# Buffers of 512 bytes or more placed at multiples of 512 bytes, small ones at the other end, one unit matrix shared

**Trace summary.** How to read it: one execution, slowest core, us unless ns; L and a number is a source line. 1 busy time by engine, 2 the same in 40 slices (tenths; PEclk the granted TensorE clock), 3 DMA queues, 4 the chain that set the end, 5 groups by cost and what they waited for, 6 DMA issues and landing times. The chain is left out here.

```text
span 2560.2 us, 30962 instructions
## 1 busy us (share of the span) xinstructions
PE 2355.1 (92%) x12028; PEld 1964.3 (77%) x12028; DVE 1614.4 (63%) x2306; ACT 1082.3 (42%) x1490; POOL 112.3 (4%) x185
## 2 busy tenths in 40 slices
PE   7999879999997989999999989987999999989997
PEld 6888667877786878777777767875778888867875
DVE  5664745558972536679996964646934555557764
ACT  4444554444444545543334632223552222234443
POOL 0000010010000010000001000010010000010000
PEclk9999999999999999999999999899999999989998
DMA  7666347566776558565556523258683322367753
GB/s 226 187 191 183 96 143 271 192 218 214 273 275 217 168 174 304 190 239 197 190 172 213 179 82 123 83 185 296 222 300 120 103 91 83 101 242 237 259 180 119
DMA packets 224610, 482.58 MB, mean 188 GB/s; under 512 B 15136, under 2 KB 53648, under 8 KB 219728
## 3 DMA queue, kind: packets, MB, share of 16 engines
q1 hardware_dynamic: 202368, 374.45, 44.7%
q0 software_dynamic: 22096, 106.15, 11.3%
HBM read 423.15 MB, written 57.40 MB: 188 GB/s over the span
## 5 line engine op out<-in xcount | busy, mean ns | idle before, releaser
L156 DVE TENSOR_TENSOR mm_lo<-mm_raw,mm_hi 128x1024 fp32r<-128x1024 f32 (+4 forms) x672 | 792.7, 1186 | 550.7 <-ACT mm_hi L149 541.7
L149 ACT CAST mm_hi<-mm_raw 128x1024 fp32r<-128x1024 f32 (+4 forms) x672 | 681.7, 1019 | 857.4 <-PE mm_acc L239 808.4
L239 PE MATMUL mm_acc<-mm_hi,mm_aT_hi 128*128 128x512 f32 (+5 forms) x2208 | 882.2, 400 | 70.4 <-DVE mm_lo L156 31.0
L239 PE MATMUL mm_acc<-mm_hi,mm_aT_lo 128*128 128x512 f32 (+5 forms) x2208 | 854.2, 387 | 0.0
L239 PE MATMUL mm_acc<-mm_lo,mm_aT_hi 128*128 128x512 f32 (+5 forms) x2208 | 853.2, 386 | 0.0
L239 PEld LDWEIGHTS mm_acc<-mm_hi,mm_aT_hi 128*128 128x128 f32 x2208 | 423.1, 192 | 165.6 <-DVE mm_lo L156 43.7
L239 PEld LDWEIGHTS mm_acc<-mm_hi,mm_aT_lo 128*128 128x128 f32 x2208 | 422.0, 191 | 77.7
L239 PEld LDWEIGHTS mm_acc<-mm_lo,mm_aT_hi 128*128 128x128 f32 x2208 | 423.5, 192 | 67.2 <-issue 1.0
L239 PE MATMUL mm_acc<-mm_hi,in_yT_hi 128*128 128x512 f32 x256 | 102.4, 400 | 4.8 <-DVE mm_lo L156 4.8
L239 PE MATMUL mm_acc<-mm_lo,in_yT_hi 128*128 128x512 f32 x256 | 101.1, 395 | 0.0
L239 PE MATMUL mm_acc<-mm_hi,in_yT_lo 128*128 128x512 f32 x256 | 101.0, 395 | 0.0
(11 more groups left out here) (596 smaller groups left out, 2432.6 us busy)
## 6 DMA issues: line engine op xcount, KB each, us to landing
mm_raw<-in_w_in SPq DMA_DIRECT2D x384, 512.0 KB, 5.3
mm_raw<-in_w_out SPq DMA_DIRECT2D x96, 512.0 KB, 5.2
mm_raw<-in_w_in SPq DMA_DIRECT2D x72, 464.0 KB, 4.0
mm_raw<-in_w_branch SPq DMA_DIRECT2D x48, 512.0 KB, 5.6
proj<-mm_stage SPq DMA_DIRECT2D x46, 512.0 KB, 3.1
mm_raw<-in_w_in SPq DMA_DIRECT2D x32, 416.0 KB, 4.9
home_tab<-s5t_tab POOLq DMA_DIRECT2D x4, 2048.0 KB, 9.5
s_tab<-home_tab POOLq DMA_DIRECT2D x8, 1024.0 KB, 5.9
```

The lines of the kernel that those rows point to most:

```text
L149: self.nc.scalar.copy(self.hi[:, c % RING, :, 0:t.w], self.raw[:, c % RAW, :, 0:t.w]).then_inc(self.hi_done, 1)
L156: self.nc.vector.tensor_tensor(self.lo[:, c % RING, :, 0:t.w], self.raw[:, c % RAW, :, 0:t.w], self.hi[:, c % RING, :, 0:t.w].bitcast(F32) ...
L239: last = nc.tensor.matmul(self.acc[s][m][:, 0:t.w], t.aT[a][:, k, m * P:(m + 1) * P], b[:, c % RING, k - k0, 0:t.w], start=(k == 0 and fir ...
```

**Timings so far.**

| what | before |
| --- | --- |
| time, median of 3 runs (lowest, highest) | 2563.9 us (2562.11, 2565.62) |
| span of the profiled execution | 2560.2 us |
| TensorE busy | 2355.1 us, 92% |
| VectorE busy | 1614.4 us, 63% |
| ScalarE busy | 1082.3 us, 42% |
| DMA queue of SyncE (q1) | 374.45 MB, 44.7% of 16 engines' span |
| DMA queue of GpSimd (q0) | 106.15 MB, 11.3% |

**Reference program.**

```python
def layer_even(x, norm_g, w_in, w_out):      # dsa + dilated attention
    h = rmsnorm(x, norm_g)
    qa, ka, va, iq, ik, iw, qb, kb, vb, gate = split_cols(h @ w_in, SPLIT0)
    ...
    return x + (y * jax.nn.silu(gate)) @ w_out

def layer_odd(x, norm_g, w_in, b_f, w_out):  # stick breaking + forgetting attention
    ...
    return x + (y * jax.nn.silu(gate)) @ w_out

# second block: x @ w_in feeds three branches (gated delta rule, RWKV-7 scan, S5 scan);
# each result goes through its w_branch, is gated and summed, then @ w_out, residual, rms_norm
def rwkv7_scan(r, w, k, v, kk, a):
    def step(state, xs):
        r_t, w_t, k_t, v_t, kk_t, a_t = xs
        sa = jnp.einsum('bhvk,bhk->bhv', state, -kk_t)
        state = (state * w_t[:, :, None, :] + sa[..., None] * (kk_t * a_t)[:, :, None, :]
                 + v_t[..., None] * k_t[:, :, None, :])
        return state, jnp.einsum('bhvk,bhk->bhv', state, r_t)
    ...
```

**Patch.** Every buffer whose bytes in a partition are 512 or more is asked to begin at a multiple of 512 bytes; a smaller one is taken from the other end of the memory. The buffer for the unit matrix of the scan `rwkv` is gone: it now uses the one that the last stage holds, and the load of that one is left to the scan, so that the last stage waits for one load less.

```diff
--- before.py
+++ after.py
@@ -20,6 +20,7 @@
 D = 2048
 EPS = 1e-6
 NEG = -1.0e30
+LINE = 512
 
 
 class Phase:
@@ -34,7 +35,10 @@
         return self
 
     def sb(self, name, shape, dt=F32):
-        return self.stack.enter_context(self.nc.sbuf_tensor(f"{self.name}_{name}", shape, dt))
+
+        n = 4 * int(np.prod(shape[1:]))
+        place = dict(side="right") if n < LINE else dict(align_bytes=LINE)
+        return self.stack.enter_context(self.nc.sbuf_tensor(f"{self.name}_{name}", shape, dt, **place))
 
     def ps(self, name, shape):
 
@@ -2037,7 +2041,7 @@
                 pace.dve(dve, 2)
 
 
-def rwkv(nc, name, C, mm, needed, behind, proj, al, be, ka, rh, vv, bonus, carry, lnx_w, lnx_b, out, early):
+def rwkv(nc, name, C, mm, needed, behind, proj, al, be, ka, rh, vv, bonus, carry, lnx_w, lnx_b, out, ident, early):
 
 
 
@@ -2052,7 +2056,6 @@
         z = ph.sb("z", [P, MT, W])
         bn = src
         cr = carry
-        ident = ph.sb("ident", [P, P])
         up1 = ph.sb("up1", [P, P])
         upi1 = ph.sb("upi1", [P, P])
         join1 = ph.sb("join1", [P, P])
@@ -2737,14 +2740,13 @@
 class TailRows:
 
 
-    def __init__(self, ph, yg, C):
-        self.ph, self.yg, self.C = ph, yg, C
+    def __init__(self, ph, yg):
+        self.ph, self.yg = ph, yg
         self.yt = ph.sb("yt", [P, MT, S_W])
         self.ident = ph.sb("ident", [P, P])
         self.y_in = ph.sem("y_in")
 
     def load(self, pool):
-        pool.dma_start(self.ident[:, :], self.C["ident"]).then_inc(self.y_in, 16)
         pool.dma_start(self.yt[:, :, :], self.yg.rearrange("(m p) d -> p m d", p=P)).then_inc(self.y_in, 16)
 
 
@@ -2785,7 +2787,7 @@
             return [([rows[:, m, (g + i) * P:(g + i + 1) * P] for i in range(4)],
                      tuple(t[:, k0 + g:k0 + g + 4, m * P:(m + 1) * P] for t in aT), ready) for m in range(MT) for g in range(0, n, 4)]
 
-        jobs_y = operand(yt, 0, KT, yT, (y_in, 32))
+        jobs_y = operand(yt, 0, KT, yT, (y_in, 16))
         jobs_a = operand(ab, 0, KT, bT[0], (a_in, 16))
         jobs_b = operand(ab, 0, KT, bT[1], (b_in, 16))
         jobs_c = operand(z, 0, KT, bT[2], (oc_done, 1))
@@ -3092,8 +3094,8 @@
             rwkv_prepare(nc, "rwp", a, mm, for_gdn + for_rwkv, late[:5], padded, rp["mu"], rp["w0"], rp["w_up"], rp["a0"], rp["a_up"],
                          rp["k_k"], rp["k_a"], rp["r_k"].rearrange("h d -> (h d)"), *rw, carry)
             with Phase(nc, "late") as ph:
-                rows = TailRows(ph, yg, a)
-                rwkv(nc, "rwk", a, mm, for_gdn + for_rwkv, late[5:], proj, *rw, carry, rp["lnx_w"], rp["lnx_b"], ob, rows.load)
+                rows = TailRows(ph, yg)
+                rwkv(nc, "rwk", a, mm, for_gdn + for_rwkv, late[5:], proj, *rw, carry, rp["lnx_w"], rp["lnx_b"], ob, rows.ident, rows.load)
                 tail(nc, "tail", mm, rows, glu, branch, out2, proj, oa, ob, p2["s5_glu_b"], p2["gate_b"], x3, a["final_norm_w_2"], out[0])
```

**Estimate beforehand.** TensorE, busy 92% of the span, was taken to bound the kernel. Engines 0 + 0, kernel start 2 and other stage starts 1 summed to 3 us, so 2563.9 becomes about 2561 us, range 2552 to 2567.

**Effect.** The kernel after takes 2551.05 us (median of 4 runs, 2545.83 to 2554.61) against 2563.23 us before (4 runs, 2562.11 to 2565.62). The profiled execution took 2554.61 us (span 2552.8 us), the slowest of the four, so its trace shows only some 7 us of the 12.

What follows compares the result with a forecast made beforehand.

Steps and rivals of the forecast that it cites:

- the expected 3 us: Whole kernel: the forecast gain, 0 + 0 + 2 + 1 us, all from transfers at stage starts where engines start empty.
- so I count 0 us for TensorE: Products on TensorE: start addresses cost nothing inside an instruction, as products on mm_aT_hi and in_yT_hi both take 395 ns; 0 us.
- What may gain is the DMA: Transfers: a better start address saves a tenth at most, hidden in steady state; 2 us at start, perhaps 1 at other stages.
- the ninth that was worked out: Loads of `raw`: about a ninth shorter once they start on a 256-byte boundary, an estimate that no row showed.
- the 2 us booked there: Kernel start: a tenth of the 20.5 us that TensorE waits until the first operands are there, 2 us gained.
- The change removes one load ... 0 us: Last stage: the removed 64 KB load of the unit matrix is named by no wait of TensorE there; 0 us.
- 0 us for VectorE: VectorE: addresses do not change its times, 1024 elements taking 1223 ns in mm_lo and 1219 ns in tail_gt; 0 us.
- The throttle: Later in the kernel: a denser feed costs another 0.3% of clock, about 2571 us; slower by over 0.2% had chance 0.07.

**Why the prediction was wrong.**

Forecast were 2561 us, a range of 2552 to 2567 and most likely no visible difference; measured were 2551.05 us and a difference clear of the noise. The direction of the expected 3 us was right, but not by the mechanism that was to bring them, and the time fell 1 us under the range.

**The main cause of the gain** lies in the matmuls themselves. Each product of the weight stream (fp32r, 128x128 by 512 columns at full clock) reads a stationary and a moving operand from the core's memory, and with 512 columns it starts 227 ns after the one before it if both begin at the same remainder modulo 256 bytes, and 232 to 234 ns after it otherwise. Before, the moving buffers began at 128 bytes past a multiple of 512, the stationary ones of the third seam at 416 and of the last stage at 192: 1,056 products at 233 ns. The change put all of them at 0. Mending only this in the kernel before, with two gaps of 224 and 192 bytes, made it 6.6 +- 1.8 us faster at equal clock, against 11.6 +- 2.8 and 10.4 +- 2.1 us for the whole change, measured twice (a line through all 126 runs takes out the mean granted clock, 1.6 us for 0.001). The gain didn't need the multiple of 512: with the moving operands at 192 the stationary ones at 192 and 448 were as fast as all at 0. And with the cost laid on the stream's own stationary operands, 64 bytes off the moving ones, the kernel took 16.7 us more than without.

**The step that failed** is "the rows show no price of the remainder inside an instruction ... so I count 0 us for TensorE". It compared the mean of a product of the weights on aT (the turned activations of the stream) with that of one on yT (those of the seams), 395 ns both, and two things hid the price. The group of yT joined two seams, one with the good difference and one with the bad. And both groups held products at the lower clock, 48 of 1664 on aT and 3 of 256 on yT, which lifted the mean on aT. Of the same products with lo, those at full clock take 389.9 ns on aT, 389.7 in the second seam and 395.2 in the third. Since a matmul overlaps with the next one, what the kernel pays is the distance of their starts, 227 ns against 233: in the trace of the kernel before, 1,056 x 6.3 ns = 6.7 us was there to be read. Why the two addresses bear on each other is not shown by these runs. The Trainium skill (SBUF — State Buffer, Who interferes with whom) gives TensorE two read ports, one for the moving operand and one for the weights, and calls them independent; read strictly, no pair of addresses should then cost anything, and the measured 6 ns do not agree with that.

**"What may gain is the DMA"**, a tenth of a transfer, did not come in that size, and no device time is shown to hang on what came. The shares of the queues stayed at 44.7% and moved from 11.3 to 11.2%; of the three kinds of 512 KB weight loads two landed faster (5.3 to 5.1 us, 5.2 to 4.9) and one later (5.6 to 5.8). Over all nine traces the 384 loads of `w_in` took 5.2 or 5.3 us to land in the six with `raw` at 128 and 5.0 or 5.1 us in the three with it at a multiple of 512: some 4%, and not a tenth, while the median packet of 2 KB took 84 ns in all nine. The Trainium skill (DMA: Bandwidth & Descriptors, How a descriptor splits into AXI transactions) has a descriptor that starts off a 256-byte boundary pay for the bytes below its start; for 2 KB that starts 128 bytes off, that is 68 beats in place of 64, so these loads would get about a seventeenth shorter (an estimate), and not the ninth that was worked out. The page speaks of the bytes fetched, and only the end written to was moved here; the packets of 84 ns show no such gain. The 20.5 us that TensorE waits at the start for the unit matrix and the first operands stayed 20.5 us, so the 2 us booked there were not gained in it.

**"The change removes one load ... 0 us"** (the unit matrix of the last stage) held as far as the trace tells: no wait of TensorE in the last stage named it before. It was not tried alone.

**"0 us for VectorE"** held: 1223 and 1219 ns both times, 1614.4 us busy both times.

**The throttle** was the way to a slower kernel, priced at 0.3% of clock. The profiled runs had 133 us at 1.2 GHz before and 142 us after, mean clock 0.974 and 0.973, and over all runs its median was 0.973 in the kernel before (56 runs) and between 0.974 and 0.975 in the kernel after (12 runs), so no loss is seen. Over all runs it is the main source of spread: the kernel before took from 2552.9 to 2571.9 us in 56 runs in two sessions, and the mean clock accounts for 58 and 66% of the variance.

**What stays open.** The whole change less the products leaves some 4 to 5 us. That this second part exists is supported twice. The kernel with everything moved but the pairs kept bad was 5.9 +- 1.9 us faster than before with its products at the old distance. The kernel with `raw` left at 128 and hi, lo and aT at 192 was 6.8 +- 2.2 us faster, of which the distances of its products give 1.4 us; so this part doesn't need the stream's buffers at multiples of 512. With the weight stream put back to 128 bytes and all else moved, the kernel was only 2.1 +- 1.9 us faster; its products were some 1 us slower in sum than before (384 of the second seam by 5.1 ns, the others 0.8 ns faster), which leaves 3 us for the other buffers.

The traces show where TensorE has this time back, but not why. At 236 places, all at full clock in eight traces, it goes from a product of the stream to one of a mixer, and often waits there for another engine's step. The sum from start to start over these places is 80.9 to 82.4 us in the three kernels with the old placement (the one with only the distances mended among them, at 82.0) and 75.7 to 79.9 us in five traces with the new one, the stream put back or not: 4 us less in the mean. The clearest single place lies 577 us in, in the set-up of the scan S5: 1.3 to 1.8 us in the three, 0.6 to 1.1 us in all six traces with the new placement. Whether a faster transfer, a faster instruction or the order of the steps shortens these waits was not tried, and they also shrink when the stream itself gets slower (75.2 us where the cost was laid on all of aT).

**What to carry to other kernels.**

Let the stationary and the moving operand of back-to-back fp32 matmuls of 512 columns begin at the same remainder modulo 256 bytes. Giving every large buffer one common alignment does it, and a 24-byte buffer between them, after which the next one begins 32 bytes on, undoes it. Judge TensorE by the distance between starts, stage by stage at full clock, not by the mean duration of a group that several stages and both clock levels share. When a change of a few microseconds is to be told from the clock's spread, take many runs and set them against their mean granted clock, or count the effect in the trace.

**What the runs showed of the hardware.**

- The addresses of a matmul's two operands bear on each other: differences of 32, 64 and 128 bytes (modulo 256) each cost 5 to 7 ns on 512 columns at 227 ns, a difference of 0 or 256 none. With a difference of 64 bytes, products of 464 columns went from 209 to 213 ns, of 384 from 173 to 174, and of 416 from 189 to 187.
- The multiple itself did nothing for the products: moving operands at 0, 128 and 192 bytes past a multiple of 512 all gave 227 ns when the difference was 0.
- VectorE's times for 1024 elements didn't change when its buffers moved from 128 or 192 bytes past a multiple of 512 to 0 (1223 and 1219 ns).
- The 384 weight loads of 512 KB landed after 5.2 or 5.3 us with the end they write to 128 bytes past a multiple of 512 (six traces) and after 5.0 or 5.1 us with it at one (three traces); the median 2 KB packet took 84 ns in all.
- When the stream's products took 26 us more, the kernel took 16.7 us more: 8 us came back as shorter waits before and among the mixers' products.
- One thousandth of the mean granted clock was worth 1.6 +- 0.3 us of 2560.
